# One state for all 130 query columns of a retention layer, with the difference of decays in the two-token score table

**Profiler page.** The page is one execution under the profiler, slowest core; times in us unless marked ns, Lnnn a source line. Parts: engine busy times, 40 slices in busy tenths (PEclk is TensorE's granted clock), DMA queues, the critical chain, the costliest instruction groups (busy, mean ns, idle before and its releaser), DMA issues.

```text
span 256.0 us, 5405 instructions; the slowest of 8 cores (252.2 to 256.0 us)
## 1 busy us (share of the span) xinstructions
PE 246.1 (96%) x1852; PEld 231.3 (90%) x1852; DVE 175.5 (69%) x373; ACT 108.6 (42%) x218; POOL 3.4 (1%) x15
## 2 busy tenths in 40 slices
PE   7589999999999999999999999999999999997995
PEld 7479999789999999999989999999999999995794
DVE  0068986788798686185788568777877747887722
ACT  0213320697712119712763464465456164461221
POOL 2000020000000000000000000000000000000000
PEclk9999999999999999999999999999999999999998
DMA  4999999993047806999999899999999999800002
GB/s 111 273 341 316 328 366 303 317 351 124 0 168 211 283 0 192 285 323 355 333 326 347 302 329 291 330 342 337 335 332 343 325 339 342 305 10 3 1 0 82
DMA packets 12074, 63.99 MB, mean 250 GB/s; under 512 B 1680, under 2 KB 3344, under 8 KB 4880
## 3 DMA queue, kind: packets, MB, share of 16 engines
q1 hardware_dynamic: 10512, 61.56, 72.8%
q10 hardware_dynamic: 1536, 2.10, 2.8%
HBM read 62.73 MB, written 0.52 MB: 247 GB/s over the span
## 4 chain that ended last, share of the span: by engine, by line
PE 77%; DMA 8%; DVE 8%; issue 3%; ACT 1%; ACTq 1%; DVEq 0%; SPq 0%
PE bank L669 20%; PE bank L370 7%; PE bank L599 6%; PE bank L376 5%; PE bank L363 5%; PE bank L365 4%; PE bank L364 4%; DMA slot<-lead 4%; DMA slot<-w_units 4%; PE bank L678 3%; PE bank L690 3%; PE bank L679 3%; DVE conv_ab L1321 2%; DVE down_lo L986 2%; PE bank L403 2%
## 5 line engine op out<-in xcount | busy, mean ns | idle before, releaser
L669 PEld LDWEIGHTS bank<-hT,slot 128*128 128x128 f32 x672 | 78.4, 190 | 1.9
L669 PE MATMUL bank<-hT,slot 128*128 128x130 f32 x672 | 78.9, 275 | 0.0
L1321 DVE SCALAR_TENSOR_TENSOR conv_ab<-bank,conv,conv_ab 128x128 f32<-128x128 f32 x84 | 29.3, 349 | 18.3 <-ACT conv_ab L943 13.8
L986 DVE TENSOR_TENSOR down_lo<-slot,down_hi 128x1024 fp32r<-128x1024 f32 x22 | 26.8, 1217 | 0.2
L782 ACT ACTIVATE down_hi<-slot 128x1024 fp32r<-128x1024 f32 x22 | 23.0, 1048 | 7.8 <-DMA slot<-w_units 7.8
L943 ACT ACTIVATE conv_ab<-bank,conv 128x128 f32<-128x128 f32 x42 | 19.0, 451 | 12.4 <-PE bank L669 12.4
L782 ACT ACTIVATE part<-slot 128x512 fp32r<-128x512 f32 (+1 forms) x20 | 17.5, 876 | 10.2 <-DMA slot<-lead 8.6
L678 PE MATMUL bank<-down_hi,g_hi 128*128 128x512 f32 x44 | 19.2, 436 | 1.8 <-DVE g_hi L1337 1.8
L955 ACT ACTIVATE conv_ab<-conv_ab 128x128 f32<-128x128 f32 x22 | 6.8, 311 | 31.9 <-DVE conv_ab L1321 31.9
L986 DVE TENSOR_TENSOR part<-slot,part 128x512 fp32r<-128x512 f32 (+1 forms) x20 | 20.1, 1006 | 0.0
L370 PE MATMUL bank<-slot,slot 128*128 128x130 f32 x160 | 18.0, 275 | 0.0
(11 more groups left out here) (226 smaller groups left out, 403.3 us busy)
## 6 DMA issues: line engine op xcount, KB each, us to landing
slot<-w_units SPq DMA_DIRECT2D x48, 1024.0 KB, 12.5
slot<-x_units SPq DMA_DIRECT2D x6, 1024.0 KB, 30.1
slot<-lead SPq DMA_DIRECT2D x4, 256.0 KB, 10.4
gains<-ln SPq DMA_DIRECT2D x1, 1024.0 KB, 10.8
ple_w<-w_units SPq DMA_DIRECT2D x1, 1024.0 KB, 12.9
slot<-xw ACTq DMA_DIRECT2D x3, 256.0 KB, 10.8
slot<-lead ACTq DMA_DIRECT2D x2, 256.0 KB, 10.5
slot<-lead SPq DMA_DIRECT2D x3, 128.0 KB, 3.2
```

The lines of the kernel that those rows point to most:

```text
L669: last = mm(dst, w[:, part, k, :], x[:, k, :], start=k == 0, stop=k == NK - 1)
L986: return V.tensor_tensor(dst, src, hi.bitcast(fp32), ALU.subtract)
L1321: last = V.scalar_tensor_tensor(out=c, in0=u, scalar=par[:, 2 - back:3 - back], in1=c, op0=ALU.mult, op1=ALU.add)
```

**Old kernel.**

| what | value |
|---|---|
| time, median of 3 runs | 255.46 us (255.23 to 255.91) |
| the profiled execution's own time | 257.53 us |
| its span, slowest core (core 4) | 256.0 us |
| spans of cores 0 to 7 | 254.8, 255.3, 253.6, 253.6, 256.0, 252.2, 255.1, 252.5 us |
| granted TensorE clock of the cores | 0.996 to 1.000 |
| TensorE matmul busy | 246.1 us (96%) |
| TensorE weight load busy | 231.3 us (90%) |
| VectorE busy | 175.5 us (69%) |
| ScalarE busy | 108.6 us (42%) |
| moved by DMA | 63.99 MB, mean 250 GB/s |

**Reference program.**

```python
intra_decay = jnp.exp(log_gamma[:, None, None] * jnp.abs(idx[:, None] - idx[None, :]))
key_decay   = jnp.exp(log_gamma[None, :] * (CHUNK - 1.0 - idx)[:, None])
query_decay = jnp.exp(log_gamma[None, :] * (idx + 1.0)[:, None])
chunk_decay = jnp.exp(log_gamma * CHUNK)
scores  = jnp.einsum('bnihd,bnjhd->bnhij', qc, kc) * intra_decay
y_intra = jnp.einsum('bnhij,bnjhe->bnihe', scores, vc)
kv      = jnp.einsum('bnjhd,bnjhe->nbhde', kc * key_decay[:, :, None], vc)
# state of a chunk = state before it * chunk_decay + kv of the chunk before
y_cross = jnp.einsum('bnihd,nbhde->bnihe', qc * query_decay[:, :, None], prev)
y = y_intra + y_cross      # then an RMS norm per head and a gate
```

**Patch.** The two halo queries now use `state_o` as well. The state product of a head covers all 130 columns in one product, and `state_p`, its copy and the second wait are gone. `state_o` already holds the keys of the block ahead, with the causal decay `g ** (i - j)`, so the query decay of the halo columns is counted from the own block's start (exponents -2 and -1), and the two-token score table holds what is missing: the difference between `g ** |i - j|` and `g ** (i - j)`, which is zero unless the key is later than the query.

```diff
-        state_p, state_o = sb("state_p", [PAIRS, RET_V]), sb("state_o", [PAIRS, RET_V])
+        state_o = sb("state_o", [PAIRS, RET_V])
...
             pe.wait_ge(st_s, 1)
             for h in range(RET_HEADS):
-                mm(retention_out(h)[:, HALO:QW], state_o[:, h // 2, :], rqT[:, h // 2, h % 2, HALO:QW], start=False,
-                   stop=False, skip_group_check=True)
-            pe.wait_ge(st_s, 2)
-            for h in range(RET_HEADS):
-                last = mm(retention_out(h)[:, 0:HALO], state_p[:, h // 2, :], rqT[:, h // 2, h % 2, 0:HALO],
-                          start=False, stop=h % 2 == 1, skip_group_check=True)
+                last = mm(retention_out(h), state_o[:, h // 2, :], rqT[:, h // 2, h % 2, :], start=False,
+                          stop=h % 2 == 1, skip_group_check=True)
                 if h % 2:
                     last.then_inc(r_y, 1)
...
             last.then_inc(st_s, 1)
-            V.tensor_copy(state_p[:, :, :], kv_front).then_inc(st_s, 1)
...
-    in_query = np.concatenate([np.arange(P - HALO, P), np.arange(P)])
+    in_query = np.arange(-HALO, P)
...
-        b[:, B_DECAY_H + h * HALO:B_DECAY_H + (h + 1) * HALO] = decay[:, P - HALO:P]
+        halo = (g ** np.abs(i - j) - g ** (i - j)) * g ** (P - 1.0 - i) * scale
+        b[:, B_DECAY_H + h * HALO:B_DECAY_H + (h + 1) * HALO] = halo[:, P - HALO:P]
```

**Outcome.** The kernel needs nearly the same time, 0.41% less.

The changed kernel takes 254.3 us (median of 20 runs); the kernel before, run beside it, 255.43 us. The ratio is 0.9959, with a 95% interval of 0.9942 to 0.9976: 1.05 us faster, between 0.6 and 1.5 us. The profiled execution took 253.92 us.

A forecast was written before the change was run, and what follows sets the result against it. The prediction took TensorE to bound the changed stretch, and late weight loads the slowest core's end: 0.79 us removed, about 0.01 us added, 0.25 of 0.78 us kept, so 255.46 - 0.25 = 255.2 us, between 254.4 and 255.9 us.

The forecast's parts named there:

- where the time comes from: Around the state products, TensorE bounds the kernel; the chain of waits runs through its matmuls without a gap.
- Their size: The halo products in the mixer: eight passes of 0.10 us each, 0.79 us removed from the chain.
- wider products: Own-state products widened by two columns to 130: about 0.01 us added to the chain.
- the copy on VectorE: VectorE's copy of the front state was held to be off the chain; no saving was counted for it.
- what reaches the end: From the mixer's end to the kernel's end: the slowest core keeps about 0.25 us of the 0.78 us.
- the FFN's weight stream: FFN loads: same bytes, started before the changed products; an earlier mixer mostly lengthens waits, except where earlier freed slots help.
- DMA engines that are busy for all of a stretch: In the FFN, from 190 to 220 us, the DMA engines are busy throughout, at 334 GB/s.
- the size of the waits for weights: Late FFN, slowest core: ScalarE waited 1.14 us for a load landing at 224.2 us; TensorE idled 1.43 us.
- The argument that the slowest core alone counts: At the end, cores waiting little for DMA gain 0.78 us but don't set the time: 252.2 against 256.0 us.
- the whole shift arriving at 254.7 us: At the kernel's end, the opposite miss: all 0.78 us arrives, giving 254.7 us, just at the 0.3% bound.

The follow-up runs named there:

- run 48: Not a run label: a one-element copy ran 48 us ahead of the subtraction. Its run: that VectorE copy added to the changed kernel; 255.27 us in one run.

**Why the prediction was wrong.**

**What was right: where the time comes from.** TensorE bounds the stretch, and the change takes eight passes of it away, the two-column products of four heads with a state of their own. Removing only them, with the copy left in place, gave 0.9955 (0.994 to 0.997) of the time before, 1.15 us less; the whole change gave 0.9959 (0.9942 to 0.9976). These eight passes are the main cause of the 1.05 us.

**Their size was a little low.** The prediction charged 0.79 us, as the chain of waits lists them, less 0.01 us for wider products. TensorE's stretch shrank by 0.88 us. Each pass with two columns cost 0.112 us, as one with 130 columns does: 32 further ones took 3.58 us. Eight times 0.112 us is 0.89 us. The chain of waits counts from end to end, and a short product ends early: it put 0.79 us down to the group and the missing 0.10 us to the six wide passes behind it, which took 0.78 us before and take 0.67 us now. That the weight load sets this pitch is argued from the trace and not tested: each pass, narrow or wide, loads 128x128 weights, and the eight loads of the narrow group follow each other without a gap, 0.97 us in all. The Trainium skill, in "TensorE: Matmul & The Clock Gate", section "LDWEIGHTS (loading the stationary operand)", gives a weight load's time by its columns, about columns / 1.2 ns. That makes an estimate of 107 ns for 128 columns, and the pitch of 112 ns in the trace is near it.

**A term was missing.** The prediction held the copy on VectorE to be off the path. As work it was. But without that instruction VectorE's subtraction that makes the low part of the FFN's first down weights starts 0.19 us sooner after the work before it, and there VectorE does bound TensorE. With the copy put back the 0.19 us were back; a copy of one element, run 48 us ahead of the subtraction, or two of them, did the same. It is the instruction, not its work; what in the chip it hangs on stays open. The time doesn't resolve it: with the copy in place the ratio to before was no worse (0.9955 against 0.9959).

**The step that failed: what reaches the end.** The prediction said that the FFN's weight stream starts ahead of the changed products, moves the same bytes at full rate and so sets the slowest core's end, which would keep 0.25 us of the 0.78 us. In fact nothing that the runs resolve was held back. TensorE's shift ahead of the first down product is 0.88 + 0.19 = 1.07 us, 1.08 us unrounded, and the time fell by 1.05 us (0.6 to 1.5). With the products of the 128 own columns issued five times, 3.57 us more of TensorE, the time rose by 3.8 us (3.3 to 4.4); with the FFN's residual products left out of the changed kernel, which takes 1.80 us more from TensorE, it stood 2.7 us (2.1 to 3.2) below the time before, of 2.88 us by the trace. In that last run the trace has the last loads land only 0.9 to 1.6 us sooner than in the changed kernel, so a little may have been given back; the times do not resolve it.

**Why it failed.** Two readings misled. First, DMA engines that are busy for all of a stretch were taken for a stream that runs at its own pace. But the loads are requested as their slots come free: the queue waited 76.1 us in 18 waits for the FFN's matmuls, and after the change 24 of the 30 requests still to come stood 1.06 to 1.09 us sooner, counted from the changed products, and the landings moved too. With TensorE 3.57 us later, the DMA engines were busy for only 0.71 to 0.89 of the stretch from 130 to 145 us, against 0.95 to 1.01 before. A full share of busy time did not show that the stream set its own pace. Second, the size of the waits for weights came from one profiled execution, which took 257.53 us, while the kernel before took 254.77 to 256.3 us in 20 runs: its slowest core had begun late, and its late weights cost it 26.54 - 24.79 = 1.75 us. That core's end was taken for the kernel's usual one. A later set of 13 runs of that kernel has its slowest core at 254.05 us on average, not at 256.0. The argument that the slowest core alone counts was sound, but its waits for weights were no fixed floor. They vary from execution to execution: TensorE's idle time behind the last weights was 1.43 us before, 0.66 us in the changed kernel, and 1.36 us with the copy put back, in an execution of 254.97 us.

**The range.** The prediction's range was 254.4 to 255.9 us, and the measured 254.3 us lie 0.1 us below the range's lower end. The prediction did name this outcome, the whole shift arriving at 254.7 us, but put it at 0.78 us and so missed the further 0.3 us.

**What to carry to other kernels.**

A product with two columns cost as much here as one with 130, each with its own weights, so fold narrow products into wide ones by changing constants where the algebra allows it. Busy DMA engines alone don't show a floor: look at what the queue's own requests wait for. Where that is the compute engine, as here, a shift of the engine can move the stream. Before a wait in a trace is charged to a change, set the profiled execution's own time beside the other runs, and compare stretches that are equal on all cores with those that vary.

**What the runs showed that was not expected.**

When the two-column state products were issued five times, forty narrow passes in a row in place of eight, TensorE's granted clock went down on all cores: from 1.00 (2.4 GHz) to 0.50 (1.2 GHz), on three cores during the passes and on five within 1.2 us of the last one's start, back to 1.00, and then to 0.81 for the FFN. The kernel took 283.55 us, 28 us more for 3.57 us of further passes. Forty passes of 128 columns at the same pitch left the clock at 0.995 to 1.000, so the narrow shape made the difference; the rows show TensorE busy for 2.00 of every 2 us in both. The Trainium skill, in "TensorE: Matmul & The Clock Gate", section "Part 1: The HAM clock gate", sets the clock by how busy TensorE has been recently. The rows have it busy without a gap when the clock fell, so this trace does not bear that out by itself. The same section names a peak-current limit that takes a die to 13/16 of the clock, which is 0.81, once three of its cores run dense matmuls. The kernel before has TensorE busy for 96% of the span, with all eight cores at 0.996 to 1.000, so here the matmuls alone did not bring it; whether 0.81 was this limit, and why it came only after the fall, no run shows.

The kernel before has eight narrow passes and kept its clock at 0.996 to 1.000, so no part of the 1.05 us is a gain of clock.
